# Where a block's choice of experts stands among the units of a decoder layer with row gathers

### Which function is being tuned?

```python
q = (xt @ w_pq).reshape(T, PEER_HEADS, 2, PEER_QDIM // 2)           # T 1024, 8 heads
s = jnp.einsum('thcd,hcnd->thcn', q, sub_keys)                      # 2 x 128 scores a head
s_top, i_top = lax.top_k(s, PEER_TOPK)                              # 16 of each 128
cand_s = s_top[:, :, 0, :, None] + s_top[:, :, 1, None, :]          # pairs of halves
best_s, best_pos = lax.top_k(cand_s.reshape(T, 8, 256), PEER_TOPK)  # 16 experts a head
experts = jnp.take_along_axis(cand_i, best_pos, axis=-1)
gates = jax.nn.softmax(best_s, axis=-1)
...
a = jax.nn.gelu(jnp.einsum('td,thkd->thk', xb, u_sel)) * gb
out = jnp.einsum('thk,thkd->td', a, v_sel)
```

### What does the change do?

For the second blocks of the groups other than the first, the first part's pieces move from the even units 30 to 56 of the group's first block (14 chances, one in every second unit) to its units 48 to 61 (14 chances, one in each). Block 0 keeps its units. A part has 13 pieces, and its indices are written in the twelfth: that is unit 52 before and unit 59 after. Nothing is added or removed.

```diff
                     if p < 28:
                         piece(3 if p < 12 else 4)
                     elif at_pair < 28 and at_pair % 2:
                         piece(PARTS_BEFORE[b] + 2)
-                    if b + 1 < BLOCKS and (b + 1) % HB and 30 <= at_pair < 58 and at_pair % 2 == 0:
+                    if b + 1 < BLOCKS and (b + 1) % HB and (30 <= at_pair < 58 and at_pair % 2 == 0 if b < HB else 48 <= at_pair < 62):
                         piece(PARTS_BEFORE[b + 1] + 1)
```

### What does the profiler show before the change?

How to read it: one execution, slowest core, us unless ns; L and a number is a source line. 1 busy time by engine, 2 the same in 40 slices (tenths; PEclk the granted TensorE clock), 3 DMA queues, 4 the chain that set the end, 5 groups by cost and what they waited for, 6 DMA issues and landing times.

```text
span 3302.2 us, 28771 instructions
## 1 busy us (share of the span) xinstructions
PE 2607.4 (79%) x7912; PEld 1410.9 (43%) x7912; DVE 2290.4 (69%) x4808; ACT 1353.8 (41%) x3634; POOL 1238.5 (38%) x1051
## 2 busy tenths in 40 slices
PE   8989889867878888777877888788878666666665
PEld 7764556444335454443334454553334222222222
DVE  2031477787776877986776877886787877767765
ACT  1122243484434334764433334673433333333333
POOL 0000143433443433343444434334445444444443
PEclk9988989989998999898988999888989888888988
DMA  6442399999999999999999999999999999999998
GB/s 259 163 183 102 133 380 420 414 377 395 421 421 400 421 417 406 371 409 412 421 409 421 403 420 401 345 377 417 411 417 417 421 422 420 416 419 410 419 418 339
DMA packets 186033, 1242.16 MB, mean 376 GB/s; under 512 B 21904, under 2 KB 31120, under 8 KB 39952
## 3 DMA queue, kind: packets, MB, share of 16 engines
q0 software_dynamic: 147456, 1073.81, 79.5%
q1 hardware_dynamic: 36112, 153.93, 12.0%
q10 hardware_dynamic: 2304, 12.58, 0.9%
HBM read 1223.73 MB, written 16.52 MB: 376 GB/s over the span
## 4 chain that ended last, share of the span: by engine, by line
DMA 40%; PE 28%; DVE 14%; issue 6%; ACT 5%; POOL 3%; DVEq 2%; ACTq 0%; SPq 0%; POOLq 0%
DMA rows<-in_experts,idx 40%; PE ps L1031 10%; PE ps L1064 6%; PE ps L1050 5%; DVE acc_v L1504 4%; DVE rows L1493 4%; POOL rows L682 3%; PE ps L1089 2%; ACT L842 1%; PE ps L1102 1%; PE ps L1107 1%; DVE gsq L1660 1%; ACT probs L842 1%; ACT L724 1%; PE ps L1017 1%
## 5 line engine op out<-in xcount | busy, mean ns | idle before, releaser
L682 POOL DMA_INDIRECT rows<-in_experts,idx x1024 | 1234.8, 1206 | 2039.2 <-PE ps L1031 864.6
L1031 PE MATMUL ps<-rows,diag 128*128 128x512 f32 x2712 | 1443.1, 669 | 497.8 <-ACT diag L735 453.8
L1493 DVE CUSTOM_DVE_ANT_0 rows<-rows,hn 128x1024 f32<-128x1024 f32 x1024 | 1238.8, 1224 | 594.1 <-DMA rows<-in_experts,idx 572.0
L1031 PEld LDWEIGHTS ps<-rows,diag 128*128 128x128 f32 x2712 | 541.3, 211 | 1237.1 <-ACT diag L735 696.7
L724 ACT ACTIVATE gelu<-dots 128x1 f32<-128x1 f32 x1024 | 207.0, 202 | 1424.8 <-DVE dots L1493 1407.3
L1504 DVE SCALAR_TENSOR_TENSOR acc_v<-rows,weight,acc_v 128x1024 f32<-128x1024 f32 x346 | 443.4, 1282 | 0.6 <-ACT weight L728 0.6
L1064 PE MATMUL ps<-T,wbuf 128*128 128x256 f32 x1536 | 362.3, 387 | 19.8 <-ACT T L886 8.8
L1064 PEld LDWEIGHTS ps<-T,wbuf 128*128 128x128 f32 x1536 | 297.3, 194 | 111.4 <-issue 52.2
L728 ACT ACTIVATE weight<-gelu,gate 128x1 f32<-128x1 f32 x1024 | 302.1, 295 | 76.0 <-DVE gate L1472 3.5
L1050 PE MATMUL ps<-wbuf,T 128*128 128x512 f32 x640 | 306.2, 616 | 24.1 <-ACT T L886 17.9
L735 ACT ACTIVATE diag<-ident,weight 128x128 f32<-128x128 f32 x678 | 272.5, 402 | 56.2 <-issue 0.8
(11 more groups left out here) (205 smaller groups left out, 1928.0 us busy)
## 6 DMA issues: line engine op xcount, KB each, us to landing
wbuf<-in_w_conv SPq DMA_DIRECT2D x24, 1024.0 KB
wbuf<-in_w_o SPq DMA_DIRECT2D x16, 1024.0 KB
wbuf<-in_w_pq SPq DMA_DIRECT2D x16, 1024.0 KB
rows<-in_experts,idx POOLq DMA_INDIRECT x1024
wbuf<-cross_a SPq DMA_DIRECT2D x12, 1024.0 KB
wbuf<-cross_b SPq DMA_DIRECT2D x12, 1024.0 KB
wbuf<-in_w_xkv SPq DMA_DIRECT2D x7, 1024.0 KB
wbuf<-in_w_cq SPq DMA_DIRECT2D x8, 768.0 KB
```

Of the source, the lines that this page charges most:

```text
L682: pool.indirect_dma_start(out=rows[n % RR][:], out_offset=None, in_=w["experts"][:, :], in_offset=bass.IndirectOffsetOnAxis(ap=idx[:, b % ...
L1031: mm = pe.matmul(ps[:, 6 + half, :], diag[:, m % DIAGS, :], rows[n % RR][:, D + half * HALFC:D + (half + 1) * HALFC], start=(k == 0), stop ...
L1493: dve.tensor_tensor_reduce(out=rows[n % RR][:, 0:D], in0=rows[n % RR][:, 0:D], in1=hn[:, b % 3, :], scale=1.0, scalar=0.0, op0=ALU.mult, o ...
```

### What were the times without the change?

| what | value |
|---|---|
| time, median of 3 runs | 3290.89 us |
| the profiled execution: its own time, span | 3304.01 us, 3302.2 us |
| busy: TensorE, DVE, ScalarE, GpSimd | 79%, 69%, 41%, 38% of the span |
| moved by DMA, mean | 1242.16 MB, 376 GB/s |
| gathered rows among it | 1073.81 MB, 1024 gathers |
| chain that ended last | DMA 40%, PE 28%, DVE 14%, issue 6%, ACT 5% |

### What happened to the run time?

The edit hardly moved the run time (-0.23%).

The changed kernel takes 3290.16 us (median of 20 runs, 3277.45 to 3296.51), the kernel before 3294.58 us in as many (3289.55 to 3301.82). The ratio of the two on record is 0.9977, 95% interval 0.9968 to 0.9985: 0.23% faster, 7.6 us of 3294.6 us, with an interval of 5 to 10.5 us. The medians by themselves lie only 4.4 us apart and the means 6.8 us, both less than the spread of single runs, so the size is known roughly and the direction surely.

A forecast was written before the change was run, and what follows sets the result against it. Gathers, at about 421 GB/s, were taken to bound the kernel nearly everywhere, except dense stages such as the attention. Terms 5 + 4 - 1.5 - 1.5 - 1 = 5 us faster took 3290.9 to 3286 us, range 3275 to 3295 us.

The forecast's parts named there:

- DVE is the limit in the third group's attention; half of the 9 us that DMA loses there comes back, 5 us.: Third group's attention: DVE, busy 19.74 and 18.62 of 20 us, holds up the row ring; about 5 us should come back.
- In the fourth group's attention TensorE is the limit, so only its 8.9 us of waits for the softmax can be given back, half of them, 4 us.: Fourth group's attention: TensorE, busy 38.05 of 40 us, is the limit; half its softmax waits, about 4 us, come back.
- Behind the attention 15 us more of DVE work just fills DVE, and costs 1.5 us in each group.: Behind both attentions: moved work fills DVE's 14.7 us of waits; the ring sometimes runs short, about 1.5 us per group.
- Block 6 costs 1 us.: Block 6: nothing gained with DMA at 416 GB/s; packing brings DVE to about 5 us a unit, costing about 1 us.
- The three costs: Forecast losses: 1.5 us behind each of the two attentions and 1 us in block 6.
- The rival of the prediction: All three blocks: DVE never limited attention; packed pieces do, 14 units each, 0.3 us too much, 3299 us; slower chance 0.15.

### Why the prediction held, and where its steps were off

The forecast was 3286 us, a gain of 5 us or 0.15%, in a range of 3275 to 3295 us; measured were 3290.16 us and a gain of 0.23% (0.15% to 0.32%), 7.6 us. Direction and range held; the gain was half again as large, and its interval just reaches down to the forecast. The level was 4 us off since it started from 3290.9 us, the median of the first three runs of the kernel before, where twenty have 3294.6. In the working, the size of the gain inside the attention came out, its reason in the fourth group did not, and costs were put in that did not show.

**The main cause.** The choice of experts of a block's first four heads is DVE work in 13 pieces. In the kernel before, ten of them stood between the units (two gathered rows each) of the third and fourth groups' attention, where DVE work holds up the ring of gathered rows; now at most three do, and the rest fills idle time of DVE behind it. The number that shows it is the time from the start of the third group's attention to 28 units behind its end: 284.3 us with all pieces packed into the attention, 277.5 and 279.5 with them in every second unit (the kernel before, two traces), 273.0 to 273.5 with them behind the attention (three traces), and 273.6 to 274.8 with them ahead of it or left out of the kernel altogether (three traces). The timed runs agree: all pieces in the attention made the kernel 0.20% slower, while taking them out toward the front (ratio 0.9975), toward the back (0.9977 and, run again, 0.9980) or leaving out those of the two blocks whose attention is concerned (0.9976) came to the same gain.

**"DVE is the limit in the third group's attention; half of the 9 us that DMA loses there comes back, 5 us."** This held. The 20 units of that attention take 121.5 and 121.9 us in two traces of the kernel before and 116.3, 116.9 and 115.0 in three with the pieces behind it: 5.6 us less in the mean. Up to 28 units behind it, 5.3 us of that are left.

**"In the fourth group's attention TensorE is the limit, so only its 8.9 us of waits for the softmax can be given back, half of them, 4 us."** The size held and the reason failed. The attention takes 131.1 and 127.9 us before and 124.8, 125.5 and 124.8 after, 4.5 us less in the mean. But the time was won where DVE was fuller than TensorE, and not in waits for the softmax, which only fell from 8.9 to 7.4 us. The two halves of this attention, before (first two rows) and after:

```profile
2083.00:2144.00 61.00, 50.35 (x221) 33.12 (x222) 54.18 (x115) 49.03 (x96) 22.10 (x17) 0.87 0.87 320
2144.00:2214.00 70.00, 64.49 (x335) 45.62 (x334) 54.05 (x119) 55.79 (x108) 28.71 (x23) 0.93 0.97 370
...
2064.00:2122.00 58.00, 49.80 (x222) 32.61 (x223) 47.05 (x65) 49.36 (x96) 22.26 (x17) 0.89 0.89 325
2122.00:2189.00 67.00, 59.95 (x335) 42.70 (x333) 46.92 (x81) 56.77 (x110) 26.65 (x24) 1.00 1.01 408
```

In the first ten units DVE was busy 54.18 of 61 us and TensorE 50.35. They take 61.5 and 61.5 us before and 57.6, 56.6 and 57.6 after, at nearly the same granted clock (0.87 before, 0.87 and 0.89 after). There the gain stands, 4.2 us. With all pieces packed into the attention the same ten units took 66.0 us. The 38.05 of 40 us of TensorE on which the forecast rested come almost wholly from the second half. There DVE was not the limit: the ten units take 69.7 and 66.4 us before and 67.2, 68.9 and 67.2 after, 0.3 us less in the mean, though DVE's busy time went down from 54.05 to 46.92 us. (Some of this hangs on whether a piece stands just ahead of the last product; the first eight of the ten units, where none does, take 52.5 and 49.5 us before, 49.7, 49.7 and 50.8 after, and 49.8 to 51.2 with the pieces ahead of the attention or left out.) What goes with the time there is the clock: the same kernel before took 69.7 us at a granted clock of 0.93 and 66.4 at 0.97. Whether a lighter DVE load causes a higher clock is not shown: over the whole of this attention it was 0.90 and 0.92 before, 0.91 with all pieces packed into it and 0.93 to 0.95 with the pieces out, but in the third group's attention it does not follow the pieces (0.93 and 0.91 before, 0.91 and 0.89 after).

The Trainium skill, page "Perfetto Trace Analysis", section Identifying the Most-Contended Engine, warns that busy time of matmuls is no good measure of how close TensorE is to its limit, and gives their pipelining as the reason. This case adds the clock to it: the same 335 matmuls of the second half kept TensorE busy 64.49 us at a granted clock of 0.93 and 59.95 us at 1.00.

**"Behind the attention 15 us more of DVE work just fills DVE, and costs 1.5 us in each group."** The first half held: DVE's busy time in the 28 units behind the third group's attention rose from 117.24 to 132.91 us, and in the fourth group DVE's idle time before the products fell from 14.7 to 3.0 us in 80 us. The cost hardly showed. Those 28 units take 156.1 and 157.6 us before and 157.1, 156.4 and 158.0 after; behind the fourth attention, 29 units take 167.9 and 167.5 before and 165.8, 165.4 and 165.1 after. The stricter comparison is with kernels that lack these pieces, from the start of the attention on: in the third group 273.0 to 273.5 us with the pieces and 274.4 and 274.8 without, so no cost; in the fourth 290.6, 290.8 and 289.9 with and 289.1 and 287.2 without, 2 us more with them, which is about what the two kernels without them differ from each other.

**"Block 6 costs 1 us."** It cost nothing. While the pieces are packed the units fall behind, at most 4.6 us: counted from the start of block 6, unit 59 of it begins at 303.9 us, for 299.3 before. Three units on, at unit 62, both stand at 314.2 us, and the 64 units take 324.1 us in both. So what heavy pieces hold up is made up for in the units behind them that have none. The ring of 8 rows, which lets gathers run on while DVE is late, is the likely reason; no run changed its depth. The gathers set the pace here, at 412 to 422 GB/s. The Trainium skill, page "Perfetto Trace Analysis", section Roofline, puts the ceiling of a core that runs alone at about 435 GB/s, the sum of its 16 DMA engines; the 420 to 422 GB/s of the undisturbed stretches here are close under it.

By the traces, then, the two gains inside the attention were 5.6 and 4.5 us, for 5 and 4 forecast. The three costs, 4 us together, did not show, and in the fourth group another 2.3 us were won behind the attention, which nothing in the sum stood for and no run explains.

**The rival of the prediction**, that DVE was never the limit in the attention and that packed pieces hold up the rows in all three blocks, is out: more DVE work in the attention made the kernel slower, and less made it faster. Its price of 3299 us was also not what its terms give, since 14 units in three blocks at 0.3 us each are 12.6 us, or 3303.5 us.

**What stays open.** By the traces the changed kernel is about 15 us faster from unit 128 on, the first unit of the third block (2147.6 and 2145.7 us before, 2130.9 and 2132.3 after), by the timed runs 7 us. Both profiled executions of before lie above its median (3304.01 and 3302.1 us against about 3295), so the sizes from traces may be too large, and the timed ratios decide on the amount. Of the 15 us, 12 lie in the two attentions and right behind them; the other 3 lie in units that no edit touches. Leaving out the pieces of block 7, which stand in block 6, besides those of blocks 3 and 5 gave a ratio of 0.9954 (5 runs, 0.9940 to 0.9969), against 0.9976 (12 runs, 0.9965 to 0.9987) with block 7's left in, though block 6 takes 323.4 and 324.5 us in the two traces. The intervals just overlap; the difference is not explained by any stretch that was looked at.

### What carries over to other kernels?

When one stream bounds a kernel nearly everywhere, look for the stretches in which its rate falls, and move movable work of the engine that is full there to a place where that engine waits for the stream: behind and ahead were equally good here, and about 15 us of work hid in 15 us of idle time. Spreading the work evenly, in every second unit of a stretch that was full, was worse than packing it where there was idle time; packed into the full stretch it was worst. Read which engine is full from each part of a stage by itself: in one attention here less DVE work shortened the first half by 4 us and the second by hardly anything. To see where a change of 0.2% acts, compare the time between the same two instructions in several traces, since whole spans differed by more than the effect; for how much it is worth, go by many timed runs.

### What was not expected of the hardware?

One trace of before had TensorE at a granted clock of 0.83 from 2160 to 2180 us, in the middle of the fourth group's attention, and its last ten units took 69.7 us; in the second trace of the same kernel they took 66.4 us. The time until the first row was taken went from 382.8 to 392.8 us between traces of kernels that are the same up to there. Both are as large as what was to be measured.
